# Strassen's seven products for the query and key projections of a two-layer fp32 kernel

## The chip, the cores and the metric

The kernel runs on one core of one Trainium2 chip as a single program. The metric is device time in microseconds (us), lowest is best. TensorE (PE) multiplies; VectorE (DVE), ScalarE (ACT) and GpSimd (POOL) do the rest; SyncE (SP) issues the weight loads and POOL the other DMAs. Everything is fp32.

## The reference, cut to what matters

One inference step of a two-layer backbone over 1024 latent tokens and 128 context tokens, width 1024. Layer 0 mixes by a long convolution and by retention, layer 1 by differential attention; each is followed by 16 routed experts. What the change touches are two input projections, `h @ w_in`, with h of 1152 x 1024:

```python
proj = h @ w_in                                   # layer 0, 1024 x 3584
hy_in, q, k, v, g = jnp.split(proj, [...])        # q, k: 512 columns each
q, k, v = jnp.split(h @ w_in, 3, axis=-1)         # layer 1, 1024 each
q, k = axial_rope(q), axial_rope(k)               # latent tokens only
```

The query and key columns are 512 + 512 in layer 0 and 1024 + 1024 in layer 1: six blocks of 512 columns.

## The kernel before, in words

Weights stream through `ring`, four slots (`NS = 4`) of 2 MB; block ("unit") n lies in slot n % 4. SP issues the loads in the order of `units`, each after its slot's former user was given back (`slotN_free`), so a load that waits holds up all behind it. ACT gives a unit back as it starts to empty the last product that used it (`give_back`).

The normalised, modulated activations lie transposed in `hT` (features on partitions, 8 blocks `k` of 128 features; 1152 tokens). A "job" is one output tile: kind "N" puts 128 tokens on the partitions and 512 output columns in one PSUM bank (8 matmuls of 512 columns, L892); kind "T" puts 128 output columns on the partitions and all 1152 tokens in three banks (24 matmuls of 384 columns, L889). The query and key blocks are T jobs, four for each unit. The profile has each fp32 matmul as two instructions, so 16 for an N job and 48 for a T job, each with its weight load.

`norm_project` interleaves PE's transposes of normalised token tiles (L905) with the first N jobs, then runs the remaining jobs:

- layer 0 (`p.`): 18 N jobs (v and g), 8 T jobs (q, k), 12 T jobs (convolution input);
- layer 1 (`q.`): 9 N jobs (first half of v, unit at column 2048), 16 T jobs (q, q, k, k), 9 N jobs (second half of v). Between the last ones stand pieces of the context tokens' attention (`behind`).

Jobs alternate between banks 0 to 2 and 3 to 5, and PE waits for ACT's copy of the job two before (`p.ev`, `q.ev`). ACT copies T jobs at L1521 (layer 0) and L1544 (layer 1), N jobs at L1516, L1518 and L1549. In layer 0 ACT and DVE also compute decay tables (`decays`) after the norm. In layer 1 DVE rotates each of the 16 heads of q and k right behind its copy (`rope`, four instructions, L2325 to L2328), then works on the context attention; POOL waits for all 16 (`q.rope`) before it fetches what the attention needs.

## Time and profile before

| | us |
|---|---|
| median of 3 runs (3789.3 to 3794.14) | 3791.15 |
| the profiled execution's own time | 3789.99 |
| its span | 3788.1 |
| PE busy | 3567.1 (94% of the span) |
| T jobs of layer 0 (20 jobs, q and k are 8 of them) | 309.76 |
| T jobs of layer 1 (16 jobs, all q and k) | 247.84 |

The busy share of PE is over the whole span; the two last lines are stretches in which PE ran without a gap. A time is read from one profiled execution and lies 1.2 us under the median.

### The profile page before, as it was taken

To read this page: it belongs to the slowest core of one execution; us is meant where nothing else is said; L and a number is where in the kernel's file an instruction comes from. 1 tells how busy PE (TensorE), PEld (TensorE's weight loads), DVE (VectorE), ACT (ScalarE), POOL (GpSimd) and SP (SyncE) were. 2 spreads that over 40 slices of the span, in tenths; PEclk is the share of its full clock that TensorE was granted. 3 is DMA by queue.
4 is the path that set the end of the run, shared out by engine and by line. 5 is a ranking of instruction groups with operands and counts; after the bars stand their busy time and mean duration, and the time that the engine had idled before them with its cause. 6 is when DMAs were issued, how large, how long until landed. Compare 5 with 4: busy or idle time off the path is not lost.

```text
span 3788.1 us, 53270 instructions
## 1 busy us (share of the span) xinstructions
PE 3567.1 (94%) x22248; PEld 2826.7 (75%) x22248; DVE 1716.0 (45%) x4170; ACT 800.5 (21%) x1869; POOL 315.4 (8%) x502
## 2 busy tenths in 40 slices
PE   6999999788979999999989999999997999999996
PEld 2344555677449999999965555888844999999996
DVE  6641012798245444444312333888824544444442
ACT  2122000121121111111131003666612111111112
POOL 0110000021100000000000000111110000000001
PEclk9999999999979999999999999999998999999998
DMA  9941011222327888888850002000032688888875
GB/s 364 334 160 45 23 70 60 81 100 108 122 103 244 278 280 294 280 279 292 289 206 22 22 1 84 18 18 18 21 119 98 206 289 279 288 294 286 280 273 207
DMA packets 281777, 647.14 MB, mean 171 GB/s; under 512 B 9421, under 2 KB 9825, under 8 KB 279874
## 3 DMA queue, kind: packets, MB, share of 16 engines
q1 hardware_dynamic: 244546, 508.14, 37.1%
q0 software_dynamic: 36992, 135.60, 11.7%
q8 instruction: 176, 2.88, 0.3%
q14 instruction: 63, 0.52, 0.0%
HBM read 580.39 MB, written 57.02 MB: 168 GB/s over the span
## 4 chain that ended last, share of the span: by engine, by line
PE 83%; DVE 8%; DMA 3%; ACT 2%; issue 2%; SPq 1%; POOL 0%; DVEq 0%; ACTq 0%; POOLq 0%
PE ps L1226 27%; PE ps L889 14%; PE ps L1252 13%; PE ps L1098 7%; PE ps L892 6%; PE ps L1342 3%; PE ps L1389 3%; PE ps L1356 2%; DMA ring<-in_w_mod 1%; PE ps L1257 1%; DVE hT L2378 1%; PE ps L1179 1%; ACT hT L1741 1%; ACT hT L1462 1%; PE ps L858 1%
## 5 line engine op out<-in xcount | busy, mean ns | idle before, releaser
L1226 PE MATMUL ps<-big,ring 128*128 128x144 f32 x8192 | 1031.8, 288 | 4.2 <-DVE big L2269 4.2
L1226 PEld LDWEIGHTS ps<-big,ring 128*128 128x128 f32 x8192 | 1014.7, 191 | 12.9 <-issue 11.6
L889 PE MATMUL ps<-hT,ring 128*128 128x384 f32 x1728 | 557.6, 486 | 0.0
L1252 PE MATMUL ps<-big,ring 128*128 128x144 f32 x4096 | 512.0, 286 | 0.0
L1252 PEld LDWEIGHTS ps<-big,ring 128*128 128x128 f32 x4096 | 505.6, 190 | 0.0
L889 PEld LDWEIGHTS ps<-hT,ring 128*128 128x128 f32 x1728 | 328.3, 190 | 229.4 <-issue 1.0
L2297 DVE TENSOR_TENSOR big<-big,ps 128x144 f32<-128x144 f32 x256 | 77.8, 304 | 502.4 <-ACT big L1673 498.9
L1673 ACT ACTIVATE big<-ps 128x144 f32<-128x144 f32 x256 | 74.3, 290 | 979.8 <-PE ps L1226 979.8
L1098 PE MATMUL ps<-ring,yT 128*128 128x512 f32 x576 | 253.1, 601 | 7.8 <-DVE yT L2151 3.5
L892 PE MATMUL ps<-ring,hT 128*128 128x512 f32 x576 | 251.9, 594 | 1.5 <-ACT big L1516 1.5
L2269 DVE TENSOR_SCALAR big<-ps,amul,modc 128x128 f32<-128x128 f32 x256 | 84.5, 402 | 319.5 <-PE ps L1179 319.4
L1098 PEld LDWEIGHTS ps<-ring,yT 128*128 128x128 f32 x576 | 110.6, 193 | 146.0 <-issue 137.2
L892 PEld LDWEIGHTS ps<-ring,hT 128*128 128x128 f32 x576 | 108.0, 191 | 129.5 <-issue 129.1
L2221 DVE TENSOR_SCALAR_CACHE_REDUCE yT<-big,yT 128x1024 f32<-128x1024 f32 (+1 forms) x240 | 193.9, 808 | 0.1
L2366 DVE TENSOR_REDUCE gst<-ps 128x1 f32<-128x1152 f32 x128 | 168.1, 1349 | 25.1 <-PE ps L1346 25.1
L1686 ACT ACTIVATE yT<-ps,modc 128x128 f32<-128x128 f32 x256 | 94.0, 367 | 394.9 <-PE ps L1252 394.9
L1741 ACT ACTIVATE hT<-ps,gst 128x1152 f32<-128x1152 f32 x128 | 155.2, 1217 | 22.1 <-DVE gst L2366 20.1
L1342 PE MATMUL ps<-big,yT 64*128 64x256 f32 x512 | 145.0, 404 | 14.5 <-ACT hT L1741 13.8
L2219 DVE TENSOR_SCALAR_CACHE_REDUCE yT<-big,yT 128x128 f32<-128x128 f32 (+6 forms) x210 | 156.0, 743 | 4.4
L1344 PE MATMUL ps<-ring 64*128 64x256 f32 x512 | 145.1, 404 | 0.0
L1389 PE MATMUL ps<-big,hT 128*128 128x128 f32 x1024 | 125.0, 275 | 0.3 <-ACT hT L1749 0.3
L2020 DVE TENSOR_SCALAR yT<-yT,colB 128x1152 f32<-128x1152 f32 x12 | 10.5, 879 | 252.9 <-ACT yT L1526 252.9
(403 smaller groups left out, 3746.4 us busy)
## 6 DMA issues: line engine op xcount, KB each, us to landing
ring<-in_moe_wg SPq DMA_DIRECT2D x64, 2048.0 KB, 10.4
ring<-in_moe_wu SPq DMA_DIRECT2D x64, 2048.0 KB, 13.5
ring<-in_moe_wd SPq DMA_DIRECT2D x64, 2048.0 KB, 11.0
ring<-in_w_mod SPq DMA_DIRECT2D x24, 2048.0 KB, 18.7
big<-aff_t POOLq DMA_DIRECT2D x30, 512.0 KB, 3.9
ring<-in_w_in_even SPq DMA_DIRECT2D x7, 2048.0 KB, 9.6
ring<-in_w_in_odd SPq DMA_DIRECT2D x6, 2048.0 KB, 10.1
big<-x_res POOLq DMA_DIRECT2D x24, 512.0 KB, 8.0
```

Of the source, the lines that this page charges most:

```text
L889: i = mm(ps[:, b + g, 0:384], w[:, k, c * P:(c + 1) * P], hTv[:, k, g * 384:(g + 1) * 384], start=k == 0, stop=k == DK - 1)
L892: i = mm(ps[:, b, :], hTv[:, k, c * P:(c + 1) * P], w[:, k, :], start=k == 0, stop=k == DK - 1)
L1098: i = mm(ps[:, j % 4, :], yTv[:, k, (j // 2) * P:(j // 2 + 1) * P], w[:, k, :], start=first and k == ks[0], stop=last and k == ks[-1])
L1226: last_mm = mm(ps[:, 3 + f % 2, g * CAP:(g + 1) * CAP], w[u - n0][:, k, c * P:(c + 1) * P], xsT[b][:, k, :], start=k == 0, stop=k == DK - 1)
L1252: last_mm = mm(ps[:, 3 + d % 2, 0:CAP], w[4 + d // 4][:, k, (d % 4) * P:(d % 4 + 1) * P], hid[:, k, :], start=k == 0, stop=k == DK - 1)
L1342: mm(ps[:, 3 * m, c:c + 256], own, kTa[near, h, c:c + 256], start=True, stop=True, tile_position=(64 * m, 0))
L1344: mm(ps[:, 3 * m + 1, c:c + 256], other, kTs[h % 2][far, c:c + 256], start=True, stop=True, tile_position=(64 - 64 * m, 0))
L1389: i = mm(ps[:, 7, 0:P], aT[:, t * P:(t + 1) * P], v, start=t == 0, stop=t == nt - 1)
L1741: A(eb[:, n % 2, m, 0:w], bank(3 * m, 3)[:, 0:w], ACT.Exp, bias=gstf[:, c + 2 + m:c + 3 + m], accum_out=gstf[:, c + 4 + m:c + 5 + m]).then ...
L2219: ch.raised(ts(junk[:, 0:t0], row[:, 0:t0], mine, 0.0, ALU.is_ge, ALU.add, accum_out=cnt[:, t, 0:1]))
L2221: ch.raised(ts(junk[:, t0:LAT], row[:, t0:LAT], mine, 0.0, ALU.is_gt, ALU.add, accum_out=cnt[:, t, 1:2]))
L2366: nc.vector.tensor_reduce(gstf[:, c + 2 + m:c + 3 + m], bank(3 * m, 3)[:, 0:w], AX.X, ALU.max, negate=True).then_inc(s("a.nm"), 1)
```

## The change

For latent tokens each query or key unit is now computed by a seven-product scheme. The 1024 x 512 weight block is cut into four quarters of 512 x 256 (output half o, feature half d), the 1024 x 1024 activations into four (feature half d, token half t). Each product multiplies one quarter or sum of quarters by one quarter or sum of the activations: 8 matmuls of 512 columns, two PSUM banks. Weight sums are made by DVE in place in the ring slot (`t.w`), sums of activations are made once for each layer by DVE (`t.h`): four of them in two ring slots that hold no weights meanwhile (`held`), the fifth in `yT` or `va`. ACT copies the first two products into two corners of the output each, DVE adds the other five into theirs (`t.acc`). The 128 context tokens are computed apart, first in each unit, by 32 matmuls of 128 columns.

The T jobs of q and k go; `rope` is called from within the unit that follows (four heads at the places `fill(0)` to `fill(3)`), its last four heads after the last unit; `decays` stands between the two units of layer 0. In layer 1 the last N jobs go through the tiles in another order, and four of the six `behind` pieces stand one job later in the job count. New counters share semaphores that are out of use: `t.h` is `f.ones`, `t.w` is `f.spec`, `t.acc` is `c.colT`.

```diff
-        even_units = w_units(a["w_in_even"][0], [2560, 3072, 1536, 2048, 0, 512, 1024])
+        even_units = w_units(a["w_in_even"][0], [2560, 3072])
+        held = {"p.": [unit(None), unit(None)]}
+        even_units += w_units(a["w_in_even"][0], [1536, 2048])
+        held["p."] += [unit(None), unit(None)]
+        even_units += w_units(a["w_in_even"][0], [0, 512, 1024])
...
-        odd_units = w_units(a["w_in_odd"][0], [2048, 0, 512, 1024, 1536, 2560])
+        odd_units = w_units(a["w_in_odd"][0], [2048])
+        held["q."] = [unit(None), unit(None)]
+        odd_units += w_units(a["w_in_odd"][0], [0, 512])
+        held["q."] += [unit(None), unit(None)]
+        odd_units += w_units(a["w_in_odd"][0], [1024, 1536])
+        held["q."] += [unit(None), unit(None)]
+        odd_units += w_units(a["w_in_odd"][0], [2560])
...
-                    + [(odd_units[5], "N", t) for t in (8,) + tuple(range(8))])
+                    + [(odd_units[5], "N", t) for t in (8, 2, 3, 4, 5, 6, 7, 0, 1)])
+        odd_sum = va[:, 2:6, 512:1024]
+        split = {"p.": dict(first=0, plain=18, units=even_units[2:4], out=(qT, kT), scale=(1.0, float(P) ** -0.5),
+                            last_sum=[yT[:, 4608:5632], yT[:, 7936:8960]]),
+                 "q.": dict(first=2, plain=T, units=odd_units[1:5], scale=(0.125, 0.125, 1.0, 1.0),
+                            out=(qTa[:, 0:4], qTa[:, 4:8], kTa[:, 0:4], kTa[:, 4:8]),
+                            last_sum=[odd_sum[:, 0:2, :], odd_sum[:, 2:4, :]])}
+        for p, sp_ in split.items():
+            sp_["sums"] = [slot(n)[:, 2048 * i:2048 * i + 2048].rearrange("p (k t) -> p k t", k=4)
+                           for n in held[p][:2] for i in range(2)]
...
+        def quadrant(n, o, d):
+            return slot(n).rearrange("p (k n) -> p k n", k=DK)[:, 4 * d:4 * d + 4, 256 * o:256 * o + 256]
+        def corner(p, u, o, t):
+            return split[p]["out"][u][:, 2 * o:2 * o + 2, 512 * t:512 * t + 512]
+        def pair(p, g):
+            return 6 if g == 7 * len(split[p]["units"]) - 1 else 2 * (g % 3)
...
+                if n in held["p."][2:] + held["q."][2:]:
+                    sp.sem_inc(s(f"slot{n % NS}_landed"), 16)
+                    return
...
+            def split_unit(p, u):
+                sp_ = split[p]
+                n, before = sp_["units"][u], sp_["first"] + u
+                ev0 = sp_["plain"] + 3 * u
+                token = lambda d, t: [hTv[:, 4 * d + k, 512 * t:512 * t + 512] for k in range(4)]
+                summed = lambda i: [sp_["sums"][i][:, k, :] for k in range(4)]
+                in_two = [sp_["last_sum"][k // 2][:, k % 2, :] for k in range(4)]
+                def released(g):
+                    if g < 3:
+                        pe.wait_ge(*at(p + "ev", sp_["plain"]))
+                        return
+                    pu, i = (g - 3) // 7, (g - 3) % 7
+                    if i < 2:
+                        pe.wait_ge(*at(p + "ev", sp_["plain"] + 3 * pu + 2 + i))
+                    else:
+                        pe.wait_ge(*at("t.acc", 5 * (sp_["first"] + pu) + i - 1))
+                def product(i, o, d, moving, sums, weights):
+                    g = 7 * u + i
+                    released(g)
+                    if sums:
+                        pe.wait_ge(*at("t.h", 5 * (p == "q.") + sums))
+                    if weights:
+                        pe.wait_ge(*at("t.w", 4 * before + weights))
+                    w = quadrant(n, o, d)
+                    for c in range(2):
+                        for k in range(4):
+                            ins = mm(ps[:, pair(p, g) + c, :], w[:, k, c * P:(c + 1) * P], moving[k],
+                                     start=k == 0, stop=k == 3)
+                    ins.then_inc(s(p + "mm"), 1)
+                landed(pe, n)
+                if u >= 2:
+                    pe.wait_ge(*at(p + "ev", ev0 - 5))
+                w = slot(n).rearrange("p (k n) -> p k n", k=DK)
+                for c in range(4):
+                    for k in range(DK):
+                        ins = mm(ps[:, 6 + u % 2, c * P:(c + 1) * P], w[:, k, c * P:(c + 1) * P], hTv[:, k, LAT:NT],
+                                 start=k == 0, stop=k == DK - 1)
+                ins.then_inc(s(p + "mm"), 1)
+                product(0, 0, 0, summed(0), 1, 0)
+                product(1, 1, 1, summed(1), 2, 0)
+                product(2, 0, 1, token(1, 1), 0, 1)
+                product(3, 1, 0, token(0, 0), 0, 1)
+                product(4, 0, 0, summed(2), 3, 2)
+                product(5, 0, 1, summed(3), 4, 3)
+                if u + 1 == len(sp_["units"]):
+                    pe.wait_ge(*at(p + "ev", ev0 + 1))
+                product(6, 1, 0, in_two, 5, 4)
...
+                for u in range(len(units_)):
+                    split_unit(pj, u)
+                sums = 5 * (split[pj]["first"] + len(units_))
+                pe.wait_ge(*at("t.acc", sums - 1))
+                for k in range(plain + 4 * len(units_), len(jobs)):
+                    if k == plain + 4 * len(units_) + 1:
+                        pe.wait_ge(*at("t.acc", sums))
...
+            def split_rows(p, u):
+                sp_ = split[p]
+                done, sc = sp_["plain"] + 8 * u, sp_["scale"][u]
+                act.wait_ge(*at(p + "mm", done + 1))
+                if u:
+                    give_back(sp_["units"][u - 1])
+                A(sp_["out"][u][:, :, LAT:NT], ps[:, 6 + u % 2, :].rearrange("p (c t) -> p c t", c=4), ACT.Copy, scale=sc
+                  ).then_inc(s(p + "ev"), 1)
+                for i, corners in enumerate((((0, 1), (1, 1)), ((1, 0), (0, 0)))):
+                    b = pair(p, 7 * u + i)
+                    act.wait_ge(*at(p + "mm", done + 2 + i))
+                    for o, t in corners:
+                        ins = A(corner(p, u, o, t), ps[:, b:b + 2, :], ACT.Copy, scale=sc)
+                    ins.then_inc(s(p + "ev"), 1)
+            def split_over(p):
+                sp_ = split[p]
+                act.wait_ge(*at(p + "mm", sp_["plain"] + 8 * len(sp_["units"])))
+                give_back(sp_["units"][-1])
+                for n in held[p]:
+                    give_back(n)
...
+            def token_sums(p, which):
+                sp_ = split[p]
+                token = lambda d, t, k=slice(0, 4): hTv[:, 4 * d + k.start:4 * d + k.stop, 512 * t:512 * t + 512]
+                for i in which:
+                    if i < 4:
+                        x, y, op = ((token(0, 1), token(1, 1), ALU.subtract), (token(1, 0), token(0, 0), ALU.subtract),
+                                    (token(0, 0), token(1, 1), ALU.add), (token(1, 0), token(1, 1), ALU.add))[i]
+                        ins = tt(sp_["sums"][i], x, y, op)
+                    else:
+                        for k in range(2):
+                            part = slice(2 * k, 2 * k + 2)
+                            ins = tt(sp_["last_sum"][k], token(0, 0, part), token(0, 1, part), ALU.add)
+                    ins.then_inc(s("t.h"), 1)
+            def split_sums(p, n1, u, fill):
+                sp_ = split[p]
+                n, done = sp_["units"][u], sp_["plain"] + 8 * u
+                before, sc = sp_["first"] + u, sp_["scale"][u]
+                q11, q12, q21, q22 = (quadrant(n, o, d) for o in range(2) for d in range(2))
+                def add(i, corners):
+                    b = pair(p, 7 * u + i)
+                    dve.wait_ge(*at(p + "mm", done + 2 + i))
+                    for o, t, sign in corners:
+                        c = corner(p, u, o, t)
+                        ins = stt(c, ps[:, b:b + 2, :], sign * sc, c, ALU.mult, ALU.add)
+                    ins.then_inc(s("t.acc"), 1)
+                    dve.wait_ge(*at("t.acc", 5 * before + i - 1))
+                if u == 0:
+                    dve.wait_ge(*at(n1 + "evA", T))
+                    dve.wait_ge(*at(n1 + "evD", T))
+                    for m in held[p][:2]:
+                        landed(dve, m)
+                    token_sums(p, (0, 1))
+                dve.wait_ge(*at(p + "mm", done + 1))
+                tt(q12, q12, q11, ALU.add)
+                tt(q21, q21, q22, ALU.add).then_inc(s("t.w"), 1)
+                if u == 0:
+                    token_sums(p, (2, 3, 4))
+                fill(0)
+                dve.wait_ge(*at(p + "mm", done + 2))
+                tt(q11, q11, q22, ALU.add).then_inc(s("t.w"), 1)
+                fill(1)
+                dve.wait_ge(*at(p + "ev", sp_["plain"] + 3 * u + 3))
+                add(2, ((0, 1, 1.0), (0, 0, -1.0)))
+                dve.wait_ge(*at("t.w", 4 * before + 2))
+                tt(q12, q12, q11, ALU.subtract).then_inc(s("t.w"), 1)
+                add(3, ((1, 0, 1.0), (1, 1, -1.0)))
+                tt(q21, q21, q11, ALU.subtract).then_inc(s("t.w"), 1)
+                fill(2)
+                add(4, ((0, 0, 1.0), (1, 1, 1.0)))
+                fill(3)
+                add(5, ((0, 0, 1.0),))
+                add(6, ((1, 1, 1.0),))
...
             norm("n10.", 0, 0, at_first, early=True)
+            split_sums("p.", "n10.", 0, lambda i: None)
             decays()
+            split_sums("p.", "n10.", 1, lambda i: None)
             short_conv()
...
-            rope()
+            for u in range(4):
+                split_sums("q.", "n11.", u, lambda i: rope((4 * u - 4 + i,)) if u else None)
+            rope(range(12, 16))
```

PE's instructions in layer 0 at the end of the N jobs. L892 is the last N job, L889 a T job. Before:

```order
L892 MATMUL ps<-ring,hT 128x512 [waits p.ev,slot1_landed]
L892 MATMUL ps<-ring,hT 128x512 x7
L889 MATMUL ps<-hT,ring 128x384 [waits p.ev,slot2_landed]
L889 MATMUL ps<-hT,ring 128x384 x23
```

In the changed kernel L937 is the last N job, L982 the context tokens, L972 the seven products:

```order
L937 MATMUL ps<-ring,hT 128x512 [waits p.ev,slot1_landed]
L937 MATMUL ps<-ring,hT 128x512 x7
L982 MATMUL ps<-hT,ring 128x128 [waits slot0_landed]
L982 MATMUL ps<-hT,ring 128x128 x31
L972 MATMUL ps<-ring 128x512 [waits f.ones,p.ev]
L972 MATMUL ps<-ring 128x512 x7
L972 MATMUL ps<-hT,ring 128x512 [waits f.spec,p.ev]
L972 MATMUL ps<-hT,ring 128x512 x7
L972 MATMUL ps<-ring 128x512 [waits f.spec,f.ones,p.ev]
L972 MATMUL ps<-ring 128x512 [waits f.spec,f.ones,c.colT]
L972 MATMUL ps<-yT,ring 128x512 [waits f.spec,f.ones,c.colT]
```

The first query block now comes from slot 0, which the N jobs used until shortly before, and the products wait for DVE as well as for ACT.

DVE's instructions in layer 1, where four heads at a time are rotated. Before, for each head:

```order
L2325 STREAM_SHUFFLE big<-yT 128x2x512 [waits q.ev,q.rope]
L2326 TENSOR_TENSOR big<-big,misc 128x2x512 [waits dve.chain]
L2327 TENSOR_TENSOR yT<-yT,misc 128x1024
L2328 TENSOR_TENSOR yT<-yT,big 128x1024 [waits dve.chain]
```

In the changed kernel, from the second unit on (L2511 to L2514 are the rotation, L2143 to L2156 weight sums, L2132 the sums into the output):

```order
L2143 TENSOR_TENSOR ring<-ring 128x4x256 [waits q.mm,c.colT]
L2144 TENSOR_TENSOR ring<-ring 128x4x256
L2511 STREAM_SHUFFLE big<-yT 128x2x512 [waits a.rope]
L2512 TENSOR_TENSOR big<-big,misc 128x2x512 [waits dve.chain]
L2513 TENSOR_TENSOR yT<-yT,misc 128x1024
L2514 TENSOR_TENSOR yT<-yT,big 128x1024 [waits dve.chain]
L2149 TENSOR_TENSOR ring<-ring 128x4x256 [waits q.mm,q.rope]
L2132 SCALAR_TENSOR_TENSOR yT<-ps,yT 128x2x512 [waits q.mm,q.ev,q.rope]
L2132 SCALAR_TENSOR_TENSOR yT<-ps,yT 128x2x512
L2154 TENSOR_TENSOR ring<-ring 128x4x256 [waits f.spec,c.colT]
```

Rotation and sums share DVE's one queue.

SP's loads of the layer-0 projection. Before, the third and fourth block had slots of their own:

```order
L463 DMA ring<-in_w_in_even 128x8x512 [waits slot1_free]
L463 DMA ring<-in_w_in_even 128x8x512 [waits slot2_free]
L463 DMA ring<-in_w_in_even 128x8x512 [waits slot3_free]
```

In the changed kernel:

```order
L508 DMA ring<-in_w_in_even 128x8x512 [waits slot1_free]
L508 DMA ring<-in_w_in_even 128x8x512 [waits slot2_free,slot3_free,slot0_free]
L508 DMA ring<-in_w_in_even 128x8x512 [waits slot1_free]
```

The third block (q) waits until slot 0 is given back for the first.

## Rows read from the trace of the kernel before

**Rows 1.** The page: busy time by engine; the chain that ended last.

```profile
PE 3567.1 (94%) x22248; PEld 2826.7 (75%) x22248; DVE 1716.0 (45%) x4170; ACT 800.5 (21%) x1869; POOL 315.4 (8%) x502
...
PE 83%; DVE 8%; DMA 3%; ACT 2%; issue 2%; SPq 1%; POOL 0%; DVEq 0%; ACTq 0%; POOLq 0%
PE ps L1226 27%; PE ps L889 14%; PE ps L1252 13%; PE ps L1098 7%; PE ps L892 6%; PE ps L1342 3%; PE ps L1389 3%; PE ps L1356 2%; DMA ring<-in_w_mod 1%; PE ps L1257 1%; DVE hT L2378 1%; PE ps L1179 1%; ACT hT L1741 1%; ACT hT L1462 1%; PE ps L858 1%
```

**Rows 2.** Timeline of PE at both projections: start, duration, group, count.

```profile
338.97 27.63 PE L892 MATMUL ps<-ring,hT 128*128 128x512 f32 x64
366.44 309.76 PE L889 MATMUL ps<-hT,ring 128*128 128x384 f32 x960
...
2030.43 247.84 PE L889 MATMUL ps<-hT,ring 128*128 128x384 f32 x768
```

**Rows 3.** Windows (PE, PEld, DVE, ACT, POOL busy, clock, DMA, GB/s).

```profile
366.40:676.20 309.80, 309.80 (x961) 182.22 (x959) 51.00 (x87) 28.64 (x30) 5.89 (x11) 1.00 0.15 56
...
2030.40:2278.20 247.80, 247.80 (x770) 146.02 (x769) 73.54 (x75) 17.55 (x16) 0.00 (x0) 1.00 0.05 17
```

**Rows 4.** Timeline of PE: bursts of fp32 matmuls with 128 columns.

```profile
773.80 9.01 PE L957 MATMUL ps<-hT,ring 128*128 128x128 f32 x64 [1.83 <-DVE big L2119]
...
792.77 10.15 PE L957 MATMUL ps<-big,ring 128*128 128x128 f32 x64 [7.72 <-DVE big L2119]
...
813.80 7.38 PE L957 MATMUL ps<-big,ring 128*128 128x128 f32 x64 [0.20 <-issue]
821.02 0.61 PE L963 MATMUL ps<-big,cdft 128*128 128x128 f32 x4
```

**Rows 5.** Timeline, layer 1: copy and rotation of one head.

```profile
2061.59 1.13 ACT L1544 ACTIVATE yT<-ps 128x1152 f32<-128x1152 f32 x1 [14.35 <-PE ps L889]
2062.83 0.01 DVE L2325 LOAD_MASK_SELECT big<-yT  x1 [10.50 <-ACT yT L1544]
2062.85 1.29 DVE L2325 STREAM_SHUFFLE big<-yT 128x1024 f32<-128x1024 f32 x1
2064.17 1.22 DVE L2326 TENSOR_TENSOR big<-big,misc 128x1024 f32<-128x1024 f32 x1
2065.32 1.22 DVE L2327 TENSOR_TENSOR yT<-yT,misc 128x1024 f32<-128x1024 f32 x1
2066.57 1.22 DVE L2328 TENSOR_TENSOR yT<-yT,big 128x1024 f32<-128x1024 f32 x1
```

**Rows 6.** Timeline of DVE: sums that read PSUM; a three-operand sum.

```profile
226.12 1.29 DVE L1904 TENSOR_TENSOR big<-ps,hT 128x512 f32<-128x512 f32 x2
...
2356.82 1.42 DVE L2378 SCALAR_TENSOR_TENSOR hT<-hT,gst 128x1152 f32<-128x1152 f32 x1
```

**Rows 7.** Timeline of SP; DMA issues of 359 to 362 us, and of the page.

```profile
359.81 7.23 SPq L463 DMA_DIRECT2D ring<-in_w_in_even  x2
...
ring<-in_w_in_even SPq DMA_DIRECT2D x1, 2048.0 KB, 7.6
...
ring<-in_w_in_even SPq DMA_DIRECT2D x7, 2048.0 KB, 9.6
```

**Rows 8.** Windows at PE's wait near 230 us; timeline of PE behind it.

```profile
225.00:230.00 5.00, 0.00 (x0) 0.00 (x0) 4.42 (x13) 3.62 (x7) 1.96 (x3) 0.86 0.49 140
230.00:235.00 5.00, 4.02 (x17) 3.77 (x18) 3.95 (x10) 2.70 (x8) 1.88 (x3) 0.50 0.54 161
...
251.24 13.97 PE L892 MATMUL ps<-ring,hT 128*128 128x512 f32 x32 [1.50 <-ACT big L1516]
265.92 13.90 PE L892 MATMUL ps<-ring,hT 128*128 128x512 f32 x32
```

**Rows 9.** Timeline of DVE, layer 0: first and last of the decay tables.

```profile
368.87 0.17 DVE L1985 TENSOR_SCALAR dk<-dk 128x8 f32<-128x8 f32 x1 [27.73 <-ACT dk L1497]
...
379.99 0.15 DVE L2011 TENSOR_SCALAR lamc<-colB 128x1 f32<-128x1 f32 x1
```

**Rows 10.** Timeline, layer 1 behind the last T job: DVE, ACT, PE.

```profile
2294.14 2.36 DVE L2335 TENSOR_REDUCE gst<-ps 128x8 f32<-128x1024 f32 x2 [9.51 <-PE ps L1285]
...
2303.36 0.69 ACT L1549 ACTIVATE big<-ps 128x512 f32<-128x512 f32 x1
...
2301.76 7.03 PE L892 MATMUL ps<-ring,hT 128*128 128x512 f32 x16
```

More of the change, by code:

```diff
@@ L915, in norm_project @@
                 pe.wait_ge(*at(p + "evD", T))
-                for k in range(per * (T - 1), len(jobs)):
+                plain, units_ = split[pj]["plain"], split[pj]["units"]
+                for k in range(per * (T - 1), plain):
+                    job(pj, jobs, k)
+                for u in range(len(units_)):
[5 more added lines that the diff above has]
+                        pe.wait_ge(*at("t.acc", sums))
                     job(pj, jobs, k)
@@ L1769, in _ @@
             norm("n10.", 0, 0, lambda t: at(f"x{t}.landed", 16), at_first, even_rows)
+            split_rows("p.", 0)
             decays()
-            for j in range(18, len(even_jobs)):
+            split_rows("p.", 1)
+            split_over("p.")
+            for j in range(26, len(even_jobs)):
                 even_job(j)
@@ L1778, in _ @@
                  rows=odd_job)
-            behind = {26: (context_exps,), 27: (kept_keys,), 28: (context_turned,), 30: (cached_keys, context_root),
-                      31: (context_out,)}
-            for j in range(T, len(odd_jobs)):
+            behind = {26: (context_exps,), 27: (kept_keys,), 29: (context_turned,), 31: (cached_keys, context_root),
+                      32: (context_out,)}
+            act.wait_ge(*at("x8.stored", 16))
+            for u in range(4):
+                split_rows("q.", u)
+            split_over("q.")
+            for j in range(T + 16, len(odd_jobs)):
                 odd_job(j)
@@ L2321, in rope @@
                 dve.wait_ge(*at("a.rope", 16))
-                for j in range(16):
-                    dve.wait_ge(*at("q.ev", T + j + 1))
+                for j in of:
                     v = halves((qTa if j < 8 else kTa)[:, j % 8, 0:LAT])
@@ L2418, in _ @@
             norm("n11.", 1, 0, early=True)
-            rope()
+            for u in range(4):
+                split_sums("q.", "n11.", u, lambda i: rope((4 * u - 4 + i,)) if u else None)
+            rope(range(12, 16))
             context_attention()
```

57 lines of the change are left out of this document (26 added, 31 removed).

## The prediction

> **What bounds the kernel now.** I read the page first. PE is busy 94% of the span and the chain that ended last is 83% PE work, 14% of it in the T jobs' line L889 [rows 1]. That says PE bounds the whole; whether it does so where the change is made is seen in the timeline. The reader is to see two unbroken stretches there: 960 instructions in 309.76 us and 768 in 247.84 us, with no wait in either [rows 2]. The windows confirm it: PE is busy for the whole of both stretches at a granted clock of 1.00, the upper level (2.4 GHz), while DVE is busy for 51.0 of 309.8 us and 73.5 of 247.8 us, and DMA for 0.15 and 0.05 of its time [rows 3]. So PE's own streaming sets the pace, and the other engines have room. Time taken off PE here moves everything behind it forward, as nothing in the program goes by an absolute time.
>
> **What is removed.** Five units of layer 0 take 309.76 us, 61.95 each; four of layer 1 take 247.84, 61.96 each [rows 2]. That is 0.3227 us for an instruction of 384 columns. It is the same in both layers although DVE, which rotates heads in the second, is busy for 30% of that stretch and for 16% of the first [rows 3]. Six units go: 371.7 us.
>
> **What PE gets instead.** A product is 8 matmuls of 512 columns, 16 instructions, the same shape as an N job. Four N jobs run from 338.97 to 366.44 us, 27.47 us or 6.87 each [rows 2]. Seven products: 48.1 us. The context tokens take 64 instructions of 128 columns. The nearest rows are the bursts of 64 at L957: from 813.80 to the next group at 821.02 is 7.22 us, another takes 9.01, and the one that came after 7.7 us of idleness 10.15 [rows 4]. The lower one ran right behind PE work, as ours does, so I take 7.3; the bounds are 7.2 and 9.0. One unit: 55.4 us, against 61.95. Gain 6.55 us a unit, 39.3 us for six (28.5 if the context part costs 9.1).
>
> By the Trainium skill (TensorE: Matmul & The Clock Gate, Back-to-back issue gap) a real stream of loads and matmuls at 128 columns runs at about 81 ns each where the bare formula gives 56, 1.45 times. The row shows no such factor: 7.22 us for 64 is 0.113 us, against 0.108 if 0.3227 us is scaled from 384 to 128 columns. By the page's factor, as an estimate, the context part would be 10.0 us and the gain 23 us, not 39.
>
> **Whether DVE keeps up.** Prices: a two-operand sum of 1024 elements 1.22 us, a rotated head 5.0 us [rows 5]; a sum that reads PSUM 1.29 us for twice 512, and 1.42 for 1152 elements of the three-operand form, so 1.26 to 1.3 for 1024 [rows 6]. One layer-1 unit: four weight sums 4.9, eight sums into the output 10.3, four heads 20, together 35 us of 55.4. Now step by step, from the unit's start (product i ends at 7.3 + 6.87 (i + 1)). First two weight sums: done at 9.8; needed by product 2 at 21.0. Rotation to 14.8. The third sum waits for product 0 (14.2): done 16.0, needed by product 4 at 34.8. Rotation to 21.0. Sums of product 2 (ends 27.9): 30.5, then the fourth weight sum 31.7, needed by product 5 at 41.6. Product 3 (34.8): 37.4, fifth sum 38.6, needed by product 6 at 48.5. Rotation 43.6, product 4's sums 46.2, rotation 51.2, product 5's 52.5, product 6 (55.4): 56.7, within the next unit's context part. Banks: product g takes the pair of g - 3, which is always emptied one product or more before. The smallest slack is 10 us, so DVE costs nothing while its instructions stay under 1.5 times their rows. In the first unit of each layer, no rotation but activation sums of 2048 elements (2.4 us each, two before the unit starts, three within): done by 17.3, needed from 34.8.
>
> In layer 0 the decay tables now lie between the units. They took DVE from 368.87 to 380.14, 11.3 us, with ACT in between [rows 9], and a further 2 us of short operations and a table load lead them. Started at 1.3 us of the second unit they end near 14.6; the two sums then at 17.1, needed at 21.0: hidden, with 4 us to spare. Without that cover each us of delay would be PE's.
>
> **What is late next.** (a) The first query block. It used to be in slot 2 long before; now it needs slot 0, given back when the last but one N job ends. The profile of before has just this event: the load into slot 0 is issued at 359.81 and takes 7.6 us, so lands at 367.4, and PE is ready for it at 366.44 [rows 2, 7]. With the signal, PE waits about 1.2 us. Bound below 1.0; above, by the page's 9.6 us for such loads, 3.2 us. PE's clock: behind a 6.7 us wait the window shows 0.50, the lower level of 1.2 GHz, and 64 instructions behind a 7.7 us wait took 2.8 us longer; behind a wait of 1.50 us 32 instructions took 13.97 us against 13.90, no fall [rows 4, 8]. So 1.2 us, at most 3.2 + 2.8 = 6.0. All other loads are issued a unit (55 us) ahead. In layer 1 the block's slot is free with the last expert, so no such wait.
>
> (b) Behind layer 1's last unit DVE has four heads left: 1.4 + 4 x 5.0 = 21.4 us, then the context maxima (2.4) at 23.8. Before it was through with them 18.4 us after the last T job, and 7.6 us later ACT had copied job 27, queued behind the exponentials [rows 10]. Now that copy ends at 31.4, while PE wants to go on to job 29 when job 28 ends, at 30.5 (2301.76 + 6.87 - 2278.1). PE waits 0.9 us, at most 3 if the rotation is slower. The rest of the tail keeps tens of us: POOL's fetches for the attention start at 22 and PE gets there at 70.
>
> (c) A small gain at the start: two 2 MB loads no longer run among the stores and x loads near 210 to 230 us. PE's 1.50 us wait at 251.24 for ACT [rows 8] may shrink. I take 0.4, between 0 and 1.5.
>
> **Sum.** 39.3 - 1.2 - 0.9 + 0.4 = 37.6 us off the profiled execution's 3789.99: 3752.4. The median is 1.2 higher, so 3753.5. Bounds of the terms: context part down to 10.8 dearer, the block's load 4.8, the tail 2.1, the start 1.1 cheaper and 0.6 of the context part: 3752 to 3771, and with the runs' own scatter (2 to 3 us) from 3749.
>
> **The rivals.**
>
> *The block's load costs a half clock as well.* If the load takes the usual 9.6 us and the clock falls for the context part, 4.8 us more: 3758. Against it is the same load's own row of 7.6.
>
> *DVE falls behind.* If its instructions take 1.5 times their rows or more, because they meet PE's reads or ACT in PSUM, its 35 us become 53 and PE waits behind each unit's late sums, and at the layer-0 tables. Two to 5 us in each of six units: 3766 to 3783. Against it: rotation and matmuls already run side by side at 5.0 us and 0.3227 us [rows 2, 5].
>
> *The context part is dear.* At 10 us a unit as in the burst of 10.15: 16 us less gain, 3770. Against: that burst came after 7.7 us of idleness.
>
> *Nothing gained.* The scheme does not shorten the step if a 512-column matmul in this setting costs 0.49 us instead of 0.43; the N jobs speak against it, as moving and stationary operand merely change places. 3791.
>
> *Slower.* DVE's queue becomes the bound of the units: at twice its rows the 35 us are 70, each of layer 1's four units lasts 70 instead of 55.4, and layer 0's second, with tables and sums, about 60. That is 4 x 14.6 + 5 = 63 us more than my sum, 3816. It decides from 1.9 times the rows on: 1.8 is a draw. No row of a DVE instruction next to PE shows this.
>
> **Chances.** Forecast, 3748 to 3759: 0.78. The block's load with the half clock, 3757 to 3762: 0.07. DVE behind, 3762 to 3783: 0.06. Context part dear, 3764 to 3772: 0.04. Nothing gained: 0.02. Slower: 0.03. A measurement of this kernel tells about 0.2% (7.6 us) from no change; faster by more 0.95, within 0.02, slower 0.03. The range for 8 in 10 is the forecast's with the load's case, somewhat wider below for a cheaper start: 3747 to 3762.
>
> **What would show it.** After: no L889 work but the convolution's 12 T jobs; a unit 55.4 us from the first context matmul to the next; 16 instructions of a product in 6.87 us; at the first query block a wait of 1.2 us that ends with a DMA of `ring<-in_w_in_even`; in layer 1 none until job 29, where 0.9 us end with ACT's copy; DVE sums of 1.2 to 1.3 us; a clock of 1.00 throughout. The prediction is wrong if PE waits for DVE inside units, if a burst of 128-column matmuls takes over 8 us, or if DVE's sums are over 1.8 us.

## The result, and the profile after

| | before | after |
|---|---|---|
| median, runs of one comparison | 3790.23 (4 runs) | 3744.89 (4 runs, 3741.74 to 3747.63) |
| ratio, 95% interval | | 0.9885 [0.9871, 0.9899] |
| profiled execution's own time | 3789.99 | 3747.63 |
| its span | 3788.1 | 3745.8 |

The kernel is faster by 45.3 us between the medians and by 42.3 us between the profiled spans. The forecast was 37.6 us off, 3753.5, with a range from 3747 to 3762: the direction is right, and the time lies 2.1 us under the range. The page (busy time by engine with the number of instructions, then the chain that ended last) of the changed kernel, beside [rows 1]:

```profile
PE 3522.1 (94%) x22152; PEld 2777.2 (74%) x22152; DVE 1830.9 (49%) x4260; ACT 801.1 (21%) x1875; POOL 316.0 (8%) x502
...
PE 83%; DVE 10%; DMA 3%; ACT 2%; issue 2%; SPq 1%; POOL 0%; DVEq 0%; ACTq 0%; POOLq 0%
```

PE is busy 45.0 us less, 40.2 us of it in the six units; DVE has 114.9 us more work. PE's timeline of the two projections answers to [rows 2]. Columns are start, duration, group and, in brackets, the wait before it:

```profile
365.37 7.41 PE L982 MATMUL ps<-hT,ring 128*128 128x128 f32 x64 [1.04 <-DMA ring<-in_w_in_even]
372.62 13.90 PE L972 MATMUL ps<-ring 128*128 128x512 f32 x32
386.35 13.90 PE L972 MATMUL ps<-hT,ring 128*128 128x512 f32 x32
400.09 13.90 PE L972 MATMUL ps<-ring 128*128 128x512 f32 x32
413.82 7.03 PE L972 MATMUL ps<-yT,ring 128*128 128x512 f32 x16
420.69 7.31 PE L982 MATMUL ps<-hT,ring 128*128 128x128 f32 x64
...
2016.09 7.31 PE L982 MATMUL ps<-hT,ring 128*128 128x128 f32 x64
...
2071.31 7.31 PE L982 MATMUL ps<-hT,ring 128*128 128x128 f32 x64
```

A unit runs from one context part to the next: 2071.31 - 2016.09 = 55.22 us. The context part is 2023.24 - 2016.09 = 7.15, a product 6.87. PE's waits in the stretches of both projections are one for the load and, in the tail of layer 1, one for ACT (engine, line, releaser, sum, times, longest), and nothing for DVE:

```profile
PE ps L982 <- DMA ring<-in_w_in_even: 1.0, 1, 1.0
...
PE ps L937 <- ACT big L1647: 0.9, 1, 0.9
```

The windows beside [rows 3] (PE, PEld, DVE, ACT, POOL busy, clock, DMA share, GB/s): PE without a gap, at the upper level of 2.4 GHz, with DVE now busy for 57% of layer 1's stretch. That is an average over four units; the third line is the third unit alone, with 34.9 us of DVE work. The second and fourth have 34.9 us too, and the first, which rotates nothing, 20.9.

```profile
365.40:475.90 110.50, 110.50 (x352) 56.93 (x353) 44.34 (x66) 15.39 (x20) 0.00 (x0) 1.00 0.11 38
2016.10:2236.90 220.80, 220.80 (x705) 113.70 (x704) 125.66 (x115) 18.49 (x21) 0.00 (x0) 1.00 0.11 38
...
2126.52:2181.73 55.21, 55.21 (x177) 28.43 (x176) 34.92 (x33) 4.47 (x5) 0.00 (x0) 1.00 0.11 39
```

Where the 42.3 us of the span come from, stage by stage, each between the starts of the same PE work in both timelines:

| stage | before | after | gain | forecast |
|---|---|---|---|---|
| start to the norm's first transposes of layer 0 | 230.98 | 230.61 | 0.4 | 0 |
| from there until PE is free for the first query unit | 135.45 | 133.54 | 1.9 | 0.4 |
| wait for its load | 0 | 1.21 | -1.2 | -1.2 |
| q and k, layer 0 | 123.92 | 110.53 | 13.4 | 13.1 |
| from there to the norm of layer 1 | 1468.53 | 1468.67 | -0.1 | 0 |
| layer 1: first half of v | 71.54 | 71.52 | 0.0 | 0 |
| q and k, layer 1 | 247.69 | 220.86 | 26.8 | 26.2 |
| tail to the attention | 70.20 | 71.33 | -1.1 | -0.9 |
| attention to the end | 1439.79 | 1437.52 | 2.3 | 0 |

The wait's 1.21 is 365.37 less the 364.16 at which the last N job would have been followed; the view puts 1.04 of it down as idle. Two lines are not as forecast: the start and the last one, which holds nothing that the change touches.

### The profile page after: what moved, and what is told of

Same layout as the page of the kernel before. It is cut to its first block, busy times and chain, and to the rows that moved or that the text cites. A ratio compares the mean times of both kernels' runs of the same rounds, so it can differ in the third digit from the quotient of the medians.

```text
span 3745.8 us, 53242 instructions
## 1 busy us (share of the span) xinstructions
PE 3522.1 (94%) x22152; PEld 2777.2 (74%) x22152; DVE 1830.9 (49%) x4260; ACT 801.1 (21%) x1875; POOL 316.0 (8%) x502
## 4 chain that ended last, share of the span: by engine, by line
PE 83%; DVE 10%; DMA 3%; ACT 2%; issue 2%; SPq 1%; POOL 0%; DVEq 0%; ACTq 0%; POOLq 0%
PE ps L1334 27%; PE ps L1360 13%; PE ps L972 8%; PE ps L1206 7%; PE ps L937 6%; PE ps L934 5%; PE ps L1450 3%; PE ps L1497 3%; PE ps L1464 2%; PE ps L903 1%; DMA ring<-in_w_mod 1%; PE ps L982 1%; PE ps L1365 1%; ACT hT L1862 1%; DVE hT L2564 1%
## 5 line engine op out<-in xcount | busy, mean ns | idle before, releaser
L937 PE MATMUL ps<-ring,hT 128*128 128x512 f32 x576 | 251.9, 593 | 0.9 <-ACT big L1647 0.9
L937 PEld LDWEIGHTS ps<-ring,hT 128*128 128x128 f32 x576 | 107.9, 191 | 129.0 <-issue 128.9
L934 PE MATMUL ps<-hT,ring 128*128 128x384 f32 x576 | 185.9, 486 | 0.0
L972 PE MATMUL ps<-ring 128*128 128x512 f32 x384 | 166.8, 592 | 0.0
L934 PEld LDWEIGHTS ps<-hT,ring 128*128 128x128 f32 x576 | 109.4, 190 | 76.5 <-issue 0.5
L972 PEld LDWEIGHTS ps<-ring 128*128 128x128 f32 x384 | 72.5, 190 | 89.0 <-issue 89.0
```

Of the source, the lines that this page charges most:

```text
L934: i = mm(ps[:, b + g, 0:384], w[:, k, c * P:(c + 1) * P], hTv[:, k, g * 384:(g + 1) * 384], start=k == 0, stop=k == DK - 1)
L937: i = mm(ps[:, b, :], hTv[:, k, c * P:(c + 1) * P], w[:, k, :], start=k == 0, stop=k == DK - 1)
L972: ins = mm(ps[:, pair(p, g) + c, :], w[:, k, c * P:(c + 1) * P], moving[k], start=k == 0, stop=k == 3)
```

## The experiments

### The changed kernel twice more: how far does a time scatter?

No edit.

> The changed kernel as it is, to see how far its time and its stages scatter. Theory (the gain is 40 us in the projections and their surroundings, what goes beyond is scatter of stages that the change does not touch): the stretch of each unit is 55.2 us again, the two projections and the start give 40 us against the kernel before, and the routing stage behind layer 1's output projection scatters by 2 to 5 us from run to run; the median gain lands between 38 and 46 us. Rival (the change shortens something further down, such as the second layer's routing, by 3 us or more each time): that stage is shorter again by the same 2 to 3 us.

> The changed kernel itself, once more, for how far its time and the stages that the change doesn't touch scatter. Theory: 3745 to 3751 as median; up to the start of the last attention as in the first profile within 0.5 us (133.5 to 134.0, one wait of 1.0 for the load, units of 55.2 us, tail 71.3 with a wait of 0.9); the stage from the out-projection to the first expert is either near 58.4 or near 61. Rival, that the first profile was a lucky one in the touched stages: they are over 1 us longer.

First: 3750.98 us (4 runs, 3742.89 to 3752.63), ratio 0.9891 [0.9876, 0.9906], 37.9 us less. Second: 3746.69 us (3742.90 to 3750.75), 0.9888 [0.9873, 0.9903], 42.0 us less. In both profiles the touched stages repeat: 133.8 and 134.0 us at the start (0.3 and 0.6 us of the wait for ACT are left there), 220.86 for layer 1's units both times, a tail of 71.32. Other stages move. The first transposes start anywhere from 227.70 to 231.55 us over the fourteen profiles of this document, and from the attention to the end of the output projection the first repeat takes 2.6 us more than the first profile.

The stage behind that, the routing up to the first expert, shows best where such a difference comes from. Counted from its first group of transposes, it takes 59.2 us in the kernel before, 56.3 in the first profile of the changed kernel, 58.9 and 56.5 in these two (61.3, 58.4, 61.0 and 58.6 if one starts at the end of the output projection, as the expectations do). PE waits there in turn for DVE, ACT and DMA, and these waits are nearly the same in both; what differs is PE's own work, three groups of small matmuls. In the kernel before:

```profile
2896.58 6.33 PE L1125 MATMUL ps<-hT,yT 128*32 128x384 f32 x48 [3.99 <-issue]
...
2907.82 1.95 PE L1136 MATMUL ps<-ident_sb,yT 128*16 128x128 f32 x9 [2.03 <-DVE yT L2205]
2910.23 3.77 PE L1145 MATMUL ps<-yT,ident_sb 16*128 16x512 f32 x4 [0.46 <-ACT yT L1639]
```

In the changed kernel's first profile:

```profile
2856.66 5.47 PE L1233 MATMUL ps<-hT,yT 128*32 128x384 f32 x48 [4.00 <-issue]
...
2867.04 1.15 PE L1244 MATMUL ps<-ident_sb,yT 128*16 128x128 f32 x9 [2.03 <-DVE yT L2392]
2868.80 2.86 PE L1253 MATMUL ps<-yT,ident_sb 16*128 16x512 f32 x4 [0.61 <-ACT yT L1760]
```

They take 12.05 and 9.48 us, 2.6 us apart. The windows over the last two groups, before and after, have a granted clock of 0.52 and 0.79 (third column from the end), mostly 1.2 GHz in one and for over half of the time 2.4 GHz in the other:

```profile
2907.82:2914.00 6.18, 5.71 (x14) 2.70 (x15) 0.25 (x3) 1.33 (x3) 1.09 (x2) 0.52 0.07 11
...
2867.04:2871.66 4.62, 4.01 (x14) 2.06 (x15) 0.24 (x3) 1.22 (x3) 0.54 (x1) 0.79 0.10 18
```

It is so in every profile: four, two of them of the changed kernel, have 56.2 to 56.5 us and a clock of 0.79 to 0.90 there; ten have 58.2 to 59.4 us and 0.51 to 0.55. The kernel before with one wait added (below, the wait on the second product) is among the four and the changed kernel's first repeat among the ten, so this is not the change's. Why the clock is higher in some executions is open.

So some 3 us in one stage, and as much in others, are chance in a single pair, and 2.6 of the 42.4 us between the profiled executions' own times are not shown to be the change's. Over the three comparisons the change gains 38 to 45 us; the stages that it touches give 39.8.

### One layer at a time

Only the `split` entry of one layer is kept, with its jobs and `behind` pieces; the other layer has its T jobs and its order of loads back (layer 0 alone, and layer 1 alone):

```diff
-        held["q."] = [unit(None), unit(None)]
+        held["q."] = []
...
-                 "q.": dict(first=2, plain=T, units=odd_units[1:5], scale=(0.125, 0.125, 1.0, 1.0),
+                 "q.": dict(first=2, plain=T, units=[], scale=(0.125, 0.125, 1.0, 1.0),
```

```diff
-        held = {"p.": [unit(None), unit(None)]}
+        held = {"p.": []}
...
-        split = {"p.": dict(first=0, plain=18, units=even_units[2:4], out=(qT, kT), scale=(1.0, float(P) ** -0.5),
+        split = {"p.": dict(first=0, plain=18, units=[], out=(qT, kT), scale=(1.0, float(P) ** -0.5),
```

> The seven products in layer 0 alone; layer 1 as before. Theory (each unit gains 61.95 - 55.2 = 6.7 us): 13.5 off in the two units, 1.0 lost to the first block's load, about 2 gained at the start, so 14 to 15 us faster than before. Rival (the start's gain is chance): 12.4.

> The seven products in layer 1 alone; layer 0 as before, its q and k blocks loaded early again. Theory: 4 x 6.7 = 26.8 off, 0.9 to 1.1 lost behind the last unit, nothing gained at the start: 25.8 us faster. Rival (something downstream of layer 1 gains as well): 28 or more.

Layer 0 alone: 3773.58 us (5 runs), ratio 0.9960 [0.9946, 0.9973], 15.3 us less. Layer 1 alone: 3765.69 us (5 runs), 0.9941 [0.9927, 0.9954], 23.2 less; its stages of units and tail are 26.8 us shorter and 1.15 longer, 25.7, as in the changed kernel. With the scatter both fit their share of the 39.8, 14.1 and 25.7. The two differ at the start: with layer 0 changed the stage before the first query unit takes 133.8 us, with layer 1 alone 135.6, and PE's wait for ACT is there as in [rows 8]:

```profile
250.20 13.97 PE L936 MATMUL ps<-ring,hT 128*128 128x512 f32 x32 [1.74 <-ACT big L1623]
```

So the gain at the start belongs to layer 0's part of the change.

### Loads of layer 0's blocks, later and earlier

In layer 0 the change does more at the start than the products: the two 2 MB loads of the q and k blocks, once issued between 200 and 214 us, now come after 357 us. First the kernel before with only that moved, with a wait in front of them; PE's second product, then its ninth (the first place proved too early):

```diff
+                    if n == even_units[2]:
+                        sp.wait_ge(*at("p.mm", 2))
```

```diff
+                    if n == even_units[2]:
+                        sp.wait_ge(*at("p.mm", 9))
```

> The kernel before with one more wait: the loads of layer 0's q and k blocks are issued only when PE has done its first two N jobs, so that they are not among the transfers of the start. Theory (those two loads held up the x tiles and PE waited 1.5 us for ACT): the wait of 1.50 us before the second pair of N jobs is gone and the first T job starts 1.5 to 2.1 us earlier. Rival (the start's gain of the changed kernel was chance): no shift of the first T job beyond 0.5 us.

> The kernel before, with one wait added: the loads of the two query and key blocks of layer 0 are issued only when PE has done the ninth of its products, well after the x tiles. No PE work changes. Theory that the changed kernel's gain at the start comes from these two 2 MB loads no longer lying among the stores and x loads before the norm: from the first transpose to the first T job 133.5 to 134.0 us instead of 135.45, PE's wait of 1.50 us for ACT's copy at the N jobs is gone or under 0.3, and PE starts the T jobs at the same time after them as before, without a wait for the load; 1.5 to 2 us faster in this stage, and 3786 to 3788 as median. Rival, that the gain comes from something else in the changed kernel (the order of DVE's or ACT's instructions, or other slots): the stage stays at 135.3 to 136 and the wait of about 1.5 us stays; median 3789.

With the wait on the second product: 3786.23 us, ratio 0.9992 [0.9983, 1.0001], the stage at 134.88 and a wait of 1.39 us left. The loads now ran among the x loads (7.7 us to landing instead of 6.7), so this one decided nothing. With the wait on the ninth: 3786.47 us (11 runs), 0.9994 [0.9985, 1.0003], the stage at 133.59 us, 1.9 less, and PE starts its second pair of N jobs without a wait:

```profile
249.51 13.90 PE L894 MATMUL ps<-ring,hT 128*128 128x512 f32 x32
```

The median moves by 2.2 us, and its interval still holds no change, so the stage decides here and not the median. And the reverse, the changed kernel with two 2 MB blocks loaded into the held slots at the start (DVE's sums overwrite them):

```diff
-        held = {"p.": [unit(None), unit(None)]}
+        held = {"p.": w_units(a["w_in_even"][0], [1536, 2048])}
...
+                    if n == held["p."][2]:
+                        sp.wait_ge(*at("t.h", 2))
```

> The changed kernel with one thing put back: the two slots that it keeps free for the activation sums are first loaded with the two 2 MB weight blocks, as in the kernel before, at the same place in the queue of loads; the sums overwrite them. Theory that these two loads at the start are what the kernel before paid for: from the first transpose to the first product 135.3 to 136 us instead of 133.5 to 133.9, with the wait of PE for ACT's copy of 1.3 us or more back, and some 2 us slower as a whole. Rival, that where the loads lie doesn't matter: the stage stays at 133.5 to 134, no wait for ACT, median within 1 us of the changed kernel's.

It took 3751.95 us (5 runs, 3743.77 to 3755.64), 5.3 more than the changed kernel beside it, of which the stage shows 1.9: 135.46 us, with the wait back. The routing, at its lower clock in this profile, shows another 2.3.

```profile
251.62 13.97 PE L939 MATMUL ps<-ring,hT 128*128 128x512 f32 x32 [1.75 <-ACT big L1626]
```

How the loads reach PE is seen on POOL, which stores the spectra (`hy_spec`) from the buffer that the x tiles then take. The timeline of POOL in the kernel before:

```profile
220.38 0.75 POOL L549 DMA_DIRECT2D hy_spec<-big  x1 [6.74 <-DMA hy_spec<-big]
...
228.72 2.41 POOL L549 DMA_DIRECT2D hy_spec<-big  x3 [3.04 <-DMA hy_spec<-big]
...
237.62 2.12 POOL L515 DMA_DIRECT2D big<-in_x_sample  x4
```

and in the changed kernel:

```profile
213.42 0.75 POOL L594 DMA_DIRECT2D hy_spec<-big  x1 [4.36 <-DVE big L2052]
...
226.43 2.25 POOL L594 DMA_DIRECT2D hy_spec<-big  x3 [7.71 <-DVE big L2052]
...
235.68 2.12 POOL L560 DMA_DIRECT2D big<-in_x_sample  x4
```

Beside the two big loads POOL waits 6.7 and 3.0 us for its own stores; without them it waits for DVE, which makes the data. The x loads go out at 235.68 instead of 237.62. Counted from PE's first transposes, which shift from profile to profile, that is 5.1 us behind them instead of 6.6; with the loads put off to the ninth product it is 4.7, with the loads put back 6.6. ACT, which waited for an x tile until 242.78 before, starts it at 240.59, and its copy for which PE waits comes 17.6 us behind the first transposes instead of 19.5.

The other profiles say the same. With the two loads early the stage took 135.45 (before), 135.46 (loads put back), 135.65 (layer 1 alone) and 135.99 us (the matmul widths below); with the loads late, in nine profiles, 133.5 to 134.0.

### How much room DVE has

In layer 1 from the second unit on, two (then eight) extra DVE sums of 1024 elements, on a buffer not in use, behind each rotated head:

```diff
+            def more(i):
+                if u:
+                    rope((4 * u - 4 + i,))
+                    tmp = va[:, 0:2, 512:1024]
+                    for _ in range(2):
+                        ch(tt(tmp, tmp, tmp, ALU.add))
...
-                split_sums("q.", "n11.", u, lambda i: rope((4 * u - 4 + i,)) if u else None)
+                split_sums("q.", "n11.", u, more)
```

> The changed kernel with two more DVE sums of 1024 elements behind each rotated head inside layer 1's units two to four, 10.4 us of DVE work more in each unit. Theory (DVE has 15 us or more to spare inside a unit and 2.7 us at the end of the last one): no wait inside the units, which stay at 55.2 us, and 2.2 us of waiting for the last sums before the first N job behind them. Rival (DVE's and PE's use of SBUF and PSUM meet, so that more DVE work slows the products): products longer than 6.87 us.

> The same with eight more sums behind each head, 41.6 us of DVE work more in each of the three units, so that DVE has 77 us to do in 55. Theory (DVE then bounds the units): PE waits inside them for the third, fourth and fifth weight sum and for the banks, 74 us in all, 49 of them before the last product ends; the kernel is slower than the one before by about 30 us. Rival (the slack was overrated): over 90 us. Products themselves stay at 6.87 us where PE does not wait.

With 10 us more of DVE work in a unit: 3750.07 us, ratio 0.9900 [0.9884, 0.9915]; layer 1's stage is 222.71 us, 1.85 longer, all of it one wait behind the last unit, which the view puts at 1.7. Inside the units there is none. With 40 us more: 3817.51 us, 1.0075 [1.0059, 1.0090]; the stage is 288.51 us, 67.65 longer, and the two N jobs behind it take 3.0 us longer too. PE's waits in it:

```profile
PE ps L972 <- DVE ring L2154: 21.6, 3, 9.4
PE ps L937 <- DVE big L2132: 20.4, 1, 20.4
PE ps L972 <- DVE yT L2132: 7.6, 1, 7.6
PE ps L972 <- DVE big L2132: 6.2, 1, 6.2
```

They sum to 55.8 us, or 56.7 between the starts of the instructions. The other 13.9 of 70.6 are PE's own work at a lower clock behind the waits, seen in the last section. So the rival "Slower" has a mechanism that can be brought about, with DVE's queue as the bound, and this change stays far from it. That its 3816 comes so near is chance: it has 70 us of DVE work in each of four units and no fall of the clock; here three units have 75.

### Width of a matmul

The rival "Nothing gained" asks whether 384 columns are cheaper than 512 in this setting. The kernel before with q and k T jobs cut as 512 + 512 + 128 columns instead of 3 x 384:

```diff
-                    if kind == "T":
+                    if kind == "T" and (jobs is odd_jobs or j < 26):
+                        for g in range(3):
+                            m = 512 if g < 2 else LAT // 8
+                            i = mm(ps[:, b + g, 0:m], w[:, k, c * P:(c + 1) * P],
+                                   hTv[:, k, g * 512:g * 512 + m], start=k == 0, stop=k == DK - 1)
+                    elif kind == "T":
```

> The kernel before with the q and k jobs of both layers cut 512 + 512 + 128 columns instead of three times 384: the same products in the changed kernel's shapes, no seven-product scheme. Theory (PE's time goes by columns; the gain is one product in eight and nothing else): a job takes 32 x 0.429 + 16 x 0.112 = 15.5 us as before, no change within 1 us in all 24 jobs. Rival (wider matmuls stream better and give part of the gain, or the 128-column part costs 0.14 us each): a job shorter by 0.3 us or longer by 0.4, 8 to 10 us over 24 jobs.

3790.17 us (11 runs), ratio 1.0003 [0.9994, 1.0012]. Both stretches stay within 0.3%, beside [rows 2]:

```profile
366.20 124.32 PE L890 MATMUL ps<-hT,ring 128*128 128x512 f32 x384
...
2032.08 248.48 PE L890 MATMUL ps<-hT,ring 128*128 128x512 f32 x768
```

Eight T jobs last 490.36 - 366.20 = 124.16 us against 123.92, and the sixteen of layer 1 248.31 us against 247.68. PE's time here goes by the columns streamed, 3 x 384 or 512 + 512 + 128; the seven products stream 7/8 of the latent columns and so take 7/8 of the time.

### Both small waits taken out

The last three N jobs of layer 0 change places, so that slot 0 is given back one job earlier, and DVE takes the context maxima before the last head:

```diff
-        even_jobs = ([(even_units[g], "N", t) for t in sum(at_first, ()) for g in range(2)]
+        even_jobs = ([(even_units[g], "N", t) for t in sum(at_first, ()) for g in range(2)][:15]
+                     + [(even_units[0], "N", at_first[2][2]), (even_units[1], "N", at_first[2][1]),
+                        (even_units[1], "N", at_first[2][2])]
...
-            rope(range(12, 16))
+            rope(range(12, 15))
+            context_maxima()
+            rope((15,))
```

> The changed kernel with two waits taken away. The last four N jobs of layer 0 are put in the order that finishes the first block's unit one job earlier, so that slot 0 is given back 6.87 us earlier; and DVE does the context maxima before the last rotated head instead of behind it. Theory: PE's wait of 1.04 us for the q block and of 0.89 us for ACT are gone, 1.9 us less in all, too little for the median to show. Rival (the load is not ready because it is queued behind something else, or the maxima make the last head late for the attention): a wait remains in one of the places.

> The changed kernel with both small waits taken out, once more, beside the changed kernel on the same chip. By its stages it should be 1.9 us faster (1.0 for the load of the first query block, 0.9 for ACT's copy before job 29). Theory: 1.5 to 2.5 us under the changed kernel's median, with no wait of PE between the first query block and the attention. Rival: the medians differ by the scatter of 3 us that stages show which none of the edits touches, and the order of the two can come out either way.

3745.77 us (ratio 0.9891 [0.9875, 0.9906]) and 3746.26 us (0.9885 [0.9870, 0.9900]). Both waits are gone in both profiles, and the tail takes 70.2 us again. PE in the second one:

```profile
364.17 7.31 PE L984 MATMUL ps<-hT,ring 128*128 128x128 f32 x64
...
2258.74 13.90 PE L939 MATMUL ps<-ring,hT 128*128 128x512 f32 x32
```

The two edits are worth 2.3 us in the stages. The medians don't show it: 0.4 us under the changed kernel on the same chip. Over all runs, eight of this version and twelve of the changed kernel, the medians are 3746.1 and 3747.1. Whether it beats the changed kernel is not settled; it beats the one before by 1.1%.

## Why the prediction was right, and where it was not

- **The units** (39.3 us). Shown, 40.2 us: 13.4 and 26.8. The product's 6.87 is exact; the context part took 7.15 instead of 7.3, and that is all of the difference. The row that it was priced by, 7.22, is not quite the unbroken stretch that the prediction took it for: PE had idled for 1.6 us shortly before it. The rule on small matmuls would have made 10.0 us of the context part (Trainium skill, TensorE: Matmul & The Clock Gate, Back-to-back issue gap), and the trace disagrees: 7.15 us for 64 is 0.112 us each.
- **DVE keeps up.** Shown: no wait for DVE, and 10 us more in each of three units cost nothing inside them, so the slack is at least what was worked out; its exact size was not measured. A layer 1 unit with rotation has 34.9 us of DVE work, as forecast (35), though by two errors that nearly cancel: the list counts four weight sums where the code and the timeline have five, 1.2 us more, and prices the sums into the output at 1.26 to 1.3 us where they took 1.2. The timeline of DVE in the third unit, which starts at 2126.52, shows it meet the computed times: the weight sum of L2154, the fourth, was forecast to end at 31.7, and ends at 31.7 (2158.2).

```profile
2154.57 2.36 DVE L2132 SCALAR_TENSOR_TENSOR big<-ps,big 128x1024 f32<-128x1024 f32 x2 [7.19 <-PE ps L972]
2156.96 1.22 DVE L2154 TENSOR_TENSOR ring<-ring 128x1024 f32<-128x1024 f32 x1
```

- **The decay tables are hidden.** Forecast to end 14.6 us into the second unit, with the sums at 17.1 and needed at 21.0. The unit starts at 420.69, so the rows say 13.8 and 16.2:

```profile
434.32 0.15 DVE L2198 TENSOR_SCALAR lamc<-colB 128x1 f32<-128x1 f32 x1
434.50 1.22 DVE L2143 TENSOR_TENSOR ring<-ring 128x1024 f32<-128x1024 f32 x1
435.65 1.22 DVE L2144 TENSOR_TENSOR ring<-ring 128x1024 f32<-128x1024 f32 x1
```

- **The first query block** (1.2 us) and **the tail** (0.9 us). Shown: 1.21 and 1.13, with the releasers named, and both go when their cause is taken out. The context part behind the wait took 7.25 us (372.62 - 365.37), so the rival with the half clock did not occur. In the tail the last context exponentials end at 2267.8 and ACT's copy of the job comes right behind them; PE waits for it:

```profile
2267.34 0.46 ACT L1820 ACTIVATE ring<-ps,gst 128x128 f32<-128x128 f32 x1
...
2267.68 0.69 ACT L1647 ACTIVATE big<-ps 128x512 f32<-128x512 f32 x1
...
2268.52 7.11 PE L937 MATMUL ps<-ring,hT 128*128 128x512 f32 x16 [0.89 <-ACT big L1647]
```

- **The step that failed is (c)**, "I take 0.4, between 0 and 1.5". The term was 1.9 us, over its own bound, and the mechanism was seen only at its end. What the loads cost was the time at which POOL could issue the x loads, two queues earlier: its stores landed late beside the loads, the x loads went out 1.6 to 1.9 us late with them, and ACT's copy came 1.9 us late. Put off in the kernel before and put back in the changed one, the loads move the stage by 1.9 us in both directions; this is shown. The bound failed because it took the idle time that one profile prints, 1.50 us, for all that there was to gain. Between the starts of the instructions the gap is longer by 1.67 us (248.70 to 251.24 before, 248.17 to 249.04 after), the matmuls around it took 0.24 us longer, and the wait itself varies: in the four profiles with early loads the view prints 1.50, 1.74, 1.75 and 2.50 us.
- **The range was too narrow below, and this is the larger part of the miss.** With the terms as measured the sum is 39.8, a median of 3751.4 instead of 3753.5, well inside the range. The other 6.5 us down to 3744.9 are scatter, for which the prediction allowed "2 to 3 us". 2.6 of them are the profiled pair's untouched stages, most of it the routing at a higher clock. 3.9 are the term "the median is 1.2 higher": the profiled execution of the changed kernel was the slowest of its four and lies 2.7 us above their median. Medians of four runs of the changed kernel came out at 3744.89, 3746.69 and 3750.98, and that of all twelve is 3747.1, so it was chance on which side of 3747 the result fell.

## What to carry to other kernels

When a load leaves a crowded stretch, look at what shared its DMA engines: which store or load then lands sooner, which queue waits on that one, and what that queue issues next. The wait that the last engine shows in one profile is no upper bound for the gain: take it between the starts of the instructions, and from more than one profile. An exchange of matmul columns for work on an idle engine can be reckoned from rows if the order of that engine's queue is followed event by event through one period; here the ends of the steps that were checked came out within 1 us. Count the instructions from the code: one was left out here. For a gain of 1% give the range at least the spread of medians between comparisons (6 us here, 3744.89 to 3750.98), and don't take one profiled execution's distance from its median for that of another kernel.

## What the runs showed that was not expected

The clock fell after shorter waits than [rows 8] had led to think. With 40 us more of DVE work PE waits in every unit from the second on, and 16 instructions behind such a wait take 8.60 to 10.07 us instead of 7.03 (PE's timeline, then windows over the work behind the first wait and behind the third, clock in the third column from the end; values between 0.50 and 1.00 are stretches with part of the time at 1.2 GHz and part at 2.4):

```profile
2113.43 8.71 PE L972 MATMUL ps<-ring 128*128 128x512 f32 x16 [3.11 <-DVE ring L2154]
...
2150.60 8.91 PE L972 MATMUL ps<-ring 128*128 128x512 f32 x16 [7.58 <-DVE yT L2132]
...
2189.20 10.07 PE L972 MATMUL ps<-ring 128*128 128x512 f32 x16 [9.09 <-DVE ring L2154]
...
2301.97 16.89 PE L937 MATMUL ps<-ring,hT 128*128 128x512 f32 x32 [20.44 <-DVE big L2132]
```

```profile
2113.50:2121.00 7.50, 7.50 (x14) 3.30 (x15) 7.40 (x8) 0.00 (x0) 0.00 (x0) 0.79 0.00 0
...
2189.20:2199.00 9.80, 9.80 (x16) 4.20 (x17) 9.63 (x10) 0.00 (x0) 0.00 (x0) 0.70 0.01 2
```

The wait of 3.11 us cost 1.7 us more behind it. Waits of 1.0 to 1.75 us cost 0.1 us behind them, and so did the one of 2.50 us in the kernel with other matmul widths (32 instructions in 13.97 us against 13.90). The wait alone doesn't decide: in [rows 4] a burst took 9.01 us behind 1.83 us of waiting, in a stretch where PE had worked in short bursts. Had the first query block's load taken the 9.6 us of [rows 7], PE would have waited 3.2 us; with 1.7 us behind it, as here, that would have cost 4.9, an estimate, nearer the rival's 6.0 than 3.2.

A DVE sum that reads PSUM for 1024 elements took 1.2 us a piece back to back (2.36 for two, and the next starts 2.39 after the first), not the 1.26 to 1.3 interpolated from [rows 6], and no dearer with PE busy throughout.
